# The permutations of the mLSTM gate rows as fp32r products of high and low parts

**Trace summary.** One profiled execution on the slowest core, in us unless ns is written; L12 is line 12 of the kernel. 1 busy time (PEld: TensorE's weight loads), 2 busy tenths in 40 slices (PEclk: granted clock), 3 DMA queues, 4 the chain that ended last, 5 costly groups with the idle time before them and its releaser, 6 DMA issues.

```text
span 1415.2 us, 18858 instructions; the slowest of 8 cores (1409.5 to 1415.2 us)
## 1 busy us (share of the span) xinstructions
PE 1338.8 (95%) x7726; PEld 1153.6 (82%) x7726; DVE 899.0 (64%) x1477; ACT 587.6 (42%) x951; POOL 14.3 (1%) x23
## 2 busy tenths in 40 slices
PE   4799999999999999989989999999999999989998
PEld 2588888888867867877979999989999997656996
DVE  3876666665565255766578777566665446665886
ACT  4322223222234353314454444344444445465775
POOL 0000000000000020000000000000000000000000
PEclk8999999999999999999999999999999999999999
DMA  9676867677675310000356665654444444363793
GB/s 299 225 254 220 259 217 266 196 247 256 226 249 196 129 34 1 1 8 1 127 186 245 218 249 180 208 191 144 150 153 138 137 163 163 119 216 118 251 342 108
DMA packets 50400, 250.91 MB, mean 177 GB/s; under 512 B 6473, under 2 KB 9097, under 8 KB 33161
## 3 DMA queue, kind: packets, MB, share of 16 engines
q1 hardware_dynamic: 50313, 249.69, 51.8%
HBM read 248.54 MB, written 1.13 MB: 176 GB/s over the span
## 4 chain that ended last, share of the span: by engine, by line
PE 84%; DVE 10%; ACT 4%; issue 1%; DMA 1%; DVEq 0%; SPq 0%; ACTq 0%
PE ps L1425 56%; PE ps L1521 4%; PE ps L1491 3%; PE ps L1480 3%; PE ps L1438 2%; PE ps L1858 2%; PE ps L1466 2%; DVE w_lo L324 1%; PE ps L1567 1%; DVE first_cols L890 1%; ACT w_hi L316 1%; PE ps L1696 1%; DVE prob L1194 1%; PE ps L1742 1%; PE ps L1934 1%
## 5 line engine op out<-in xcount | busy, mean ns | idle before, releaser
L324 DVE TENSOR_TENSOR w_lo<-w_raw,w_hi 128x1024 fp32r<-128x1024 f32 (+2 forms) x296 | 317.8, 1113 | 299.5 <-ACT w_hi L316 298.9
L316 ACT CAST w_hi<-w_raw 128x1024 fp32r<-128x1024 f32 (+2 forms) x296 | 270.5, 960 | 477.2 <-PE ps L1425 412.9
L1425 PE MATMUL ps<-hx_hi,w_hi 128*128 128x310 f32 (+2 forms) x1000 | 334.0, 334 | 3.1 <-DVE w_lo L324 3.1
L1425 PE MATMUL ps<-hx_lo,w_hi 128*128 128x310 f32 (+2 forms) x1000 | 333.9, 334 | 0.0
L1425 PE MATMUL ps<-hx_hi,w_lo 128*128 128x310 f32 (+2 forms) x1000 | 333.8, 334 | 0.0
L1425 PEld LDWEIGHTS ps<-hx_hi,w_hi 128*128 128x128 f32 x1000 | 188.5, 189 | 18.8 <-issue 2.1
L1425 PEld LDWEIGHTS ps<-hx_hi,w_lo 128*128 128x128 f32 x1000 | 188.7, 189 | 14.8
L1425 PEld LDWEIGHTS ps<-hx_lo,w_hi 128*128 128x128 f32 x1000 | 188.6, 189 | 14.9
L890 DVE SCALAR_TENSOR_TENSOR ada_ring<-ada_ring,cond 128x1024 f32<-128x1024 f32 x128 | 152.4, 1221 | 48.3 <-DMA ada_ring<-in_ada_w 48.1
L1425 PE MATMUL ps<-hh_hi,w_hi 128*128 128x308 f32 (+1 forms) x528 | 176.6, 334 | 1.4 <-DVE hh_lo L1048 1.4
L1425 PE MATMUL ps<-hh_hi,w_lo 128*128 128x308 f32 (+1 forms) x528 | 176.4, 334 | 0.0
(11 more groups left out here) (323 smaller groups left out, 1912.2 us busy)
## 6 DMA issues: line engine op xcount, KB each, us to landing
w_raw<-in_ffn_gu SPq DMA_DIRECT2D x66, 1024.0 KB, 5.7
ada_ring<-in_ada_w SPq DMA_DIRECT2D x128, 512.0 KB, 6.4
w_raw<-in_ffn_dn SPq DMA_DIRECT2D x48, 704.0 KB, 4.7
more_raw<-in_last_gu SPq DMA_DIRECT2D x15, 1024.0 KB, 9.3
first_cols<-in_ada_first SPq DMA_DIRECT2D x8, 1024.0 KB, 26.2
w_raw<-in_even_in SPq DMA_DIRECT2D x8, 1024.0 KB, 7.6
w_raw<-in_last_gu SPq DMA_DIRECT2D x7, 1024.0 KB, 8.2
w_raw<-in_odd_in SPq DMA_DIRECT2D x6, 1024.0 KB, 5.3
```

What stands on the lines that cost most here:

```text
L316: nc.scalar.copy(w_hi[:, c % SPLIT, part], raw(c)[:, part]).then_inc(hi_done, 1)
L324: nc.vector.tensor_tensor(w_lo[:, c % SPLIT, part], raw(c)[:, part], w_hi[:, c % SPLIT, part], ALU.subtract).then_inc(lo_done, 1)
L1425: ins = nc.tensor.matmul(out, w, a[:, k0 + t, 0:n], start=first and t == 0 and w is wh and a is hi, stop=last and t == tiles - 1 and w is wl)
```

**Starting point.**

| What | Before |
|---|---|
| Time, median of 2 runs (lowest to highest) | 1473.43 us (1416.69 to 1530.17) |
| Profiled execution, own time | 1416.95 us |
| Its span, slowest core (all cores) | 1415.2 us (1409.5 to 1415.2) |
| PE / DVE / ACT / POOL busy | 95% / 64% / 42% / 1% |
| Mean granted TensorE clock, eight cores | 0.987 to 0.995 |
| PE's share of the chain of waits | 84% |

**Computes.**

```python
def even_mixer(h, w_in, g_qa, g_kva, w_qb, w_kvb, gate_b, g_mout, w_out,
               ctx_ckv=None, ctx_krope=None, m_state=None, rope=None):
...
    q_a, kv_a, k_rope, mq, mk, mv, mo, mg = jnp.split(h @ w_in, EVEN_SPLIT_IDX, axis=-1)
...
    gates = jnp.transpose((mg + gate_b).astype(jnp.float32).reshape(bsz, t_len, 4, M_HEADS), (2, 0, 3, 1))
    h_f, cf, nf_, mf = mlstm_scan(mqh, mkh, mvh, gates[0], jax.nn.log_sigmoid(gates[1]),
                                  c0[:, 0], n0[:, 0], m0[:, 0])
...
def mlstm_scan(q, k, v, log_i, log_f, c0, n0, m0):
...
        bcum = jnp.cumsum(lf, axis=-1)
        dmat = jnp.where(causal, bcum[..., :, None] - bcum[..., None, :] + li[..., None, :], NEG)
        inter = m[..., None] + bcum
        mt = jnp.maximum(inter, dmat.max(-1))
```

**Patch.** The two permutations are converted in place by GpSimd to fp32r. The transposed gates are kept as a high part (ACT) and a low part (the rest, DVE), in a stationary tile of 100 columns that holds the columns 0 to 63 and again, from 64, the columns shifted by 4: one product gives both gate sets, in rows 0 to 35 and 64 to 99 of one PSUM bank. `nat` is likewise split into a high and a low part. For the columns both parts stand side by side as the moving operand and DVE adds the two results; for the rows of M they are added up in PSUM. Two key products move ahead of the wait for `nat`, the rows of M move to bank 5, and the fourth `q_nope` product waits for the low part of `stack`. Cut to its core:

```diff
@@ -183,11 +183,17 @@
             with ExitStack() as part:
-                pm = esb("pm", [P, SB, T], F32, part)
-                row_n, row_w, row_f, row_a, row_m = (esb(n, [P, T], F32, part) for n in ("row_n", "row_w", "row_f", "row_a", "row_m"))
+                pm = esb("pm", [P, SB, T], F32R, part)
+                row_n, row_w = (esb(n, [P, T], F32, part) for n in ("row_n", "row_w"))
+                pm_t = esb("pm_t", [P, SB, T], F32R, part)
+                nat = esb("nat", [P, SB, 2, 4, GROWS], F32R, part)
+                row_f, row_a, row_m = (esb(n, [P, T], F32, part) for n in ("row_f", "row_a", "row_m"))
                 lsq = row_a
-                gt, nat = esb("gt", [P, SB, 40], F32, part), esb("nat", [P, SB, 4, GROWS], F32, part)
-                pm_t = esb("pm_t", [P, SB, T], F32, part)
+                gt_hi, gt_lo = (esb(n, [P, SB, 64 + GROWS], F32R, part) for n in ("gt_hi", "gt_lo"))
+            with ExitStack() as part:
+                pm_f = esb("pm_f", [P, SB, T], F32, part)
+                esb("rows_place", [P, 2, T], F32, part)
+                pm_t_f = esb("pm_t_f", [P, SB, T], F32, part)
             with ExitStack() as part:
@@ -464,6 +471,11 @@
 
+            pool.wait_ge(mix_loaded, 16 * 9)
+            nc.gpsimd.tensor_copy(pm[:], pm_f[:]).then_inc(pm_ready, 1)
+            pool.wait_ge(pm_ready, 1)
+            nc.gpsimd.tensor_copy(pm_t[:], pm_t_f[:]).then_inc(pm_ready, 1)
+            pool.wait_ge(pm_ready, 2)
             pool.wait_ge(const_made, 2)
@@ -660,7 +672,9 @@
                 act.wait_ge(g_turned, 1)
-                nc.scalar.copy(gt[:], ps[:, 6, :].rearrange("p (s g) -> p s g", s=SB)[:, :, 0:40]).then_inc(gt_ready, 1)
+                for own, of in ((slice(0, 64), slice(0, 64)), (slice(64, 64 + GROWS), slice(4, 4 + GROWS))):
+                    ins = nc.scalar.copy(gt_hi[:, :, own], ps[:, 6, :].rearrange("p (s g) -> p s g", s=SB)[:, :, of])
+                ins.then_inc(gt_high, 1)
 
@@ -668,7 +682,7 @@
                 act.wait_ge(rows_set, 1)
-                rows = slice(0, GROWS)
+                rows = slice(64, 64 + GROWS)
                 link(act, act_chain, nc.scalar.activation(row_w[rows], ps[rows, 6, :], ACT.Abs, bias=rows_in[rows, 1:2]))
@@ -682,9 +696,8 @@
                 for j in range(2):
-                    ins = nc.scalar.copy(nat[:, 2 * j:2 * j + 2],
-                                         ps[:, 3 + j, 0:8 * GROWS].rearrange("p (s w g) -> p s w g", s=2, w=4))
-                ins.then_inc(r_nat, 1)
+                    nc.scalar.copy(nat[:, 2 * j:2 * j + 2, 0],
+                                   ps[:, 3 + j, 0:8 * GROWS].rearrange("p (s w g) -> p s w g", s=2, w=4)).then_inc(nat_high, 1)
 
@@ -727,11 +740,10 @@
                 act.wait_ge(r_cols, 1)
-                nc.scalar.copy(acol[:], ps[:, 6, 0:SB * GROWS].rearrange("p (s g) -> p s g", s=SB))
-                nc.scalar.activation(ecol[0:TB], ps[0:TB, 6, SB * GROWS:SB * GROWS + 6 * GROWS].rearrange(
-                    "p (b w g) -> p b w g", b=3, w=2), ACT.Exp)
                 link(act, act_chain, nc.scalar.copy(stack[:], zero_col[:, 0:1].broadcast_to((P, W))))
-                nc.scalar.copy(stack[0:GROWS], ps[0:GROWS, 7, 0:W]).then_inc(r_hi, 1)
+                nc.scalar.copy(stack[0:GROWS], ps[0:GROWS, 5, 0:W])
+                act.wait_ge(r_sums, 1)
+                nc.scalar.activation(ecol[0:TB], ecol[0:TB], ACT.Exp).then_inc(r_hi, 1)
                 weights_of(0)
@@ -1126,12 +1138,18 @@
                                                op0=ALU.mult, op1=ALU.mult).then_inc(lora_ready, 1)
+                dve.wait_ge(gt_high, 1)
+                for own, of in ((slice(0, 64), slice(0, 64)), (slice(64, 64 + GROWS), slice(4, 4 + GROWS))):
+                    ins = nc.vector.tensor_tensor(gt_lo[:, :, own], ps[:, 6, :].rearrange("p (s g) -> p s g", s=SB)[:, :, of],
+                                                  gt_hi[:, :, own].bitcast(F32), ALU.subtract)
+                ins.then_inc(gt_ready, 1)
                 split_lo(dve, c + 7)
...
                 dve.wait_ge(cont_loaded, 16)
-                link(dve, dve_chain, nc.vector.tensor_scalar(row_n[rows], ps[rows, 6, :], rows_in[rows, 1:2], 0.0, ALU.add, ALU.min))
-                link(dve, dve_chain, nc.vector.tensor_tensor(row_n[rows], row_n[rows], row_w[rows], ALU.subtract))
+                far = slice(64, 64 + GROWS)
+                link(dve, dve_chain, nc.vector.tensor_scalar(row_n[far], ps[far, 6, :], rows_in[far, 1:2], 0.0, ALU.add, ALU.min))
+                link(dve, dve_chain, nc.vector.tensor_tensor(row_n[rows], row_n[far], row_w[far], ALU.subtract))
 
@@ -1140,7 +1158,7 @@
                 link(dve, dve_chain, ins)
-                link(dve, dve_chain, nc.vector.scalar_tensor_tensor(out=row_a[rows], in0=ps[rows, 7, :], scalar=rows_in[rows, 0:1],
+                link(dve, dve_chain, nc.vector.scalar_tensor_tensor(out=row_a[rows], in0=ps[rows, 6, :], scalar=rows_in[rows, 0:1],
                                                                     in1=row_f[rows], op0=ALU.add, op1=ALU.subtract))
@@ -1158,6 +1176,12 @@
                 nc.vector.tensor_tensor(krr[rr, PAST:], krr[rr, PAST:], tmp[rr, 0], ALU.add).then_inc(kr_ready, 1)
+                for j in range(2):
+                    dve.wait_ge(nat_high, j + 1)
+                    ins = nc.vector.tensor_tensor(nat[:, 2 * j:2 * j + 2, 1],
+                                                  ps[:, 3 + j, 0:8 * GROWS].rearrange("p (s w g) -> p s w g", s=2, w=4),
+                                                  nat[:, 2 * j:2 * j + 2, 0].bitcast(F32), ALU.subtract)
+                ins.then_inc(r_nat, 1)
             def dve_mla():
@@ -1205,8 +1229,15 @@
                 peaks(0)
+                dve.wait_ge(r_cols, 1)
+                a_sums = ps[:, 6, 0:2 * SB * GROWS].rearrange("p (s y g) -> p s y g", s=SB, y=2)
+                e_sums = ps[0:TB, 7, 0:12 * GROWS].rearrange("p (b y g) -> p b y g", b=3, y=2)
+                for to, sums in ((acol[:], a_sums), (ecol[0:TB].rearrange("p b w g -> p b (w g)"), e_sums)):
+                    link(dve, dve_chain, nc.vector.tensor_copy(to, sums[:, :, 0]))
+                    ins = nc.vector.tensor_tensor(to, to, sums[:, :, 1], ALU.add)
+                ins.then_inc(r_sums, 1)
                 dve.wait_ge(r_hi, 1)
-                nc.vector.tensor_tensor(stack[64:64 + GROWS], ps[0:GROWS, 7, 0:W], stack[0:GROWS].bitcast(F32),
+                nc.vector.tensor_tensor(stack[64:64 + GROWS], ps[0:GROWS, 5, 0:W], stack[0:GROWS].bitcast(F32),
                                         ALU.subtract).then_inc(r_stack, 1)
@@ -1661,10 +1692,11 @@
                 pe.wait_ge(mix_loaded, 16 * 9)
-                for bank, at in ((7, 0), (6, 4)):
-                    for j in range(SB):
-                        ins = nc.tensor.matmul(ps[0:GROWS, bank, :], gt[:, j, at:at + GROWS], pm[:, j, :], start=j == 0,
-                                               stop=j == SB - 1)
+                pe.wait_ge(pm_ready, 2)
+                for j in range(SB):
+                    for gt in (gt_hi, gt_lo):
+                        ins = nc.tensor.matmul(ps[0:64 + GROWS, 6, :], gt[:, j], pm[:, j, :], start=j == 0 and gt is gt_hi,
+                                               stop=j == SB - 1 and gt is gt_lo)
                 ins.then_inc(g_rows, 1)
@@ -1714,17 +1746,20 @@
                         for j in range(SB):
-                            nc.tensor.matmul(ps[:, 6, b * GROWS:(b + 1) * GROWS], pm_t[:, j, b * P:(b + 1) * P], nat[:, j, 0, :],
+                            nc.tensor.matmul(ps[:, 6, 2 * b * GROWS:2 * (b + 1) * GROWS], pm_t[:, j, b * P:(b + 1) * P], nat[:, j, :, 0, :],
                                              start=j == 0, stop=j == SB - 1)
...
                     for b in range(3):
-                        at = (SB + 2 * b) * GROWS
                         for j in range(SB):
-                            nc.tensor.matmul(ps[0:TB, 6, at:at + 2 * GROWS], pm_t[:, j, b * TB:(b + 1) * TB],
-                                             nat[:, j, 1:3, :].rearrange("p w g -> p (w g)"), start=j == 0, stop=j == SB - 1)
+                            nc.tensor.matmul(ps[0:TB, 7, 4 * b * GROWS:4 * (b + 1) * GROWS], pm_t[:, j, b * TB:(b + 1) * TB],
+                                             nat[:, j, :, 1:3, :].rearrange("p y w g -> p y (w g)"), start=j == 0, stop=j == SB - 1)
+
+                def m_rows():
                     for j in range(SB):
-                        ins = nc.tensor.matmul(ps[0:GROWS, 7, 0:W], nat[:, j, 3, :], pm_t[:, j, 0:W], start=j == 0, stop=j == SB - 1)
+                        for y in range(2):
+                            ins = nc.tensor.matmul(ps[0:GROWS, 5, 0:W], nat[:, j, y, 3, :], pm_t[:, j, 0:W], start=j == 0 and y == 0,
+                                                   stop=j == SB - 1 and y == 1)
                     ins.then_inc(r_cols, 1)
@@ -1765,12 +1800,12 @@
                 q_nope(0)
```

(16 more changed lines are left out.)

**Predicted.** The prediction took PE, back to back in the chain of waits, as the bound unless another engine's wait replaces it. 2.96 + 3.7 - 0.3 = 6.4 us less of 1416.95 gave 1410.5 us, range 1406.5 to 1415.5.

**Outcome.** Run time went down by 0.52%.

| What | Before | After |
|---|---|---|
| Time, median of the runs | 1417.00 us (8 runs) | 1409.73 us (9 runs) |
| Ratio, with its 95% interval | 1 | 0.9948 (0.9937 to 0.9959) |
| Profiled execution, own time | 1416.95 us | 1409.08 us |
| Span of the slowest core (all cores) | 1415.2 us (1409.5 to 1415.2) | 1407.3 us (1402.3 to 1407.3) |
| PE / DVE / ACT / POOL busy, slowest core | 95% / 64% / 42% / 1% | 94% / 64% / 42% / 1% |

The kernel became 7.3 us faster, by the interval 5.8 to 8.9 us; the ratio leaves out one far slower execution of each kernel, 1530.17 and 1442.83 us. It was 482.40 to 548.22 us before, and every term of the change lies in it.

The account below looks back on a forecast made before the run.

Parts of the forecast that it names:

- The size and the place: Where the change acts, PE runs back to back, so PE time removed counts: 6.4 us less of 1416.95 us.
- The gate rows: Gate-row products: 6.99 us become 1.86 us, but PE waits about 2.2 us for the v_m copies; gain 2.96 us.
- The columns: Column and M-row products, 3.54, 2.17 and 2.23 us, become 1.8, 1.3 and 1.1 us: 3.7 us less.
- What was given back: Between last permutation product and stack's low part, four small DVE operations and an exponential replace four ACT operations: 0.3 us more.
- the low part of `nat`: The later subtraction for nat fits behind the two key products moved ahead of it.
- The room of GpSimd: GpSimd's two matrix conversions have over 50 us of room, as the matrices landed near 436 us.
- The way to slower: Behind PE's new 2 us hole the clock falls to 1.2 GHz and 16.74 us of products take twice as long: 1427 us.
- The rest: The rest of the program is unchanged and follows PE, so the gain reaches the end, perhaps less a little.

**Why the prediction was right.**

**The size and the place.** The prediction was 1410.5 us, from 6.4 us less than 1416.95; measured were 1409.73 us, and 6.45 us less in the stretch of the program that holds the whole change, from the second block of 48 mLSTM value products to the two key products behind the last latent values. The main cause is that the permutations take less of PE's time, where PE worked without a break and everything waited for it: from 6.99 to 1.8 us for the gate rows and from 7.94 to 3.97 us for the columns. Each half alone, on cores with an undisturbed clock, shortened the stretch from 65.82 us, by 2.8 us for the gate rows and by 3.6 us for the columns, and the two add up to what the change does.

**The gate rows.** The prediction said that PE loses 5.1 us of work but the kernel gains only 2.96 us, since the next products wait until ACT has copied the mLSTM values out of PSUM (`v_m`). The trace after the change shows 2.90 us and PE idle for 2.25 us (said: about 2.2). Letting ACT copy `v_m` before its cast took the idle time down to 0.31 us and another 1.9 us off the stretch; the same edit in the kernel before changed nothing (65.82 us). So the copies were the cut-off, and only behind short gate rows. In one reason the prediction was wrong: it had the copies start when the product ahead of the gate rows ends. Before the change that product ended at 493.60 us and the copies started at 495.58 us, with ACT's 1.99 us cast of the next weight chunk between them. As the sum took the end of the copies from their row, the cast was in it unseen; but the cast is nearly the whole of PE's idle time, and the reason as it stands leaves out the 1.9 us that ACT's order was worth.

**The columns.** The prediction took 0.11 us for a short fp32r product and 0.14 us for one of 312 columns. The 16, 12 and 8 products took 1.71, 1.08 and 1.18 us, so 0.107, 0.090 and 0.148 us each, and 3.97 us were saved where 3.7 had been said. Most of the miss is the twelve, each of which took 0.02 us less than said.

**What was given back.** Said were 0.3 us for the four small DVE operations and the exponential that now stand between the last permutation product and the low part of `stack`; measured were 0.34 us up to the key products. 0.10 us more went into the 72 products behind the idle time, which the sum did not have. That the low part of `nat` would be ready behind two key products held: from 495.57 to 527.80 us PE had no break. The miss of 0.27 us in the columns and those of 0.06, 0.04 and 0.10 us elsewhere point opposite ways, so that 6.4 came as near to 6.45 as it did is partly luck.

**The room of GpSimd.** The prediction said that GpSimd's conversions of the two matrices have over 50 us of room. They do, as far as PE's use of the matrices goes. It did not see that they meet VectorE: an operation of DVE grew from 0.75 to 2.38 us beside them. No cost of that is seen: with the conversions moved 37 us later the kernel took 1410.67 us, no less than 1409.73 us, though on another occasion, so that about a microsecond stays open. The step was right in its result and incomplete in its reason.

**The way to slower.** The prediction feared that the new idle time lets the granted clock fall to 1.2 GHz for all of the products behind it, which would cost 16.7 us. On core 0 of the profiled execution, the slowest one, it did fall, but for a fraction of that time: the 72 products took 18.26 us there for 16.84 us on core 7, 1.4 us more. The event came and its price was put twelve times too high; that the idle time brings it about is suggested, not shown, as the part on the hardware says.

**The rest.** The medians differ by 7.3 us, the stretch and the sum by 6.4, and the interval, 5.8 to 8.9 us, holds both. The prediction let the gain of the stretch go one to one into the slowest core. The cores do not bear that out: those with a mean granted clock of 0.994 or more spanned 1409.5 to 1411.1 us in the profiled execution before (three cores), and a median of 1403.85 us after the change (32 cores in ten executions), some 6 us less; those at 0.986 to 0.991 spanned 1411.3 to 1415.2 us before (five cores, median 1414.9) and a median of 1406.0 us after (43 cores), some 9 us less. The slowest core was one of the second kind in the profiled execution before and in nine of ten executions after. So the cores' clock has a part in the 7.3 us, and that it came within 0.8 us of the forecast is partly luck. What made the second kind gain more is not shown. One candidate is seen: before the change two of eight cores lost 1.7 us to a fall of the clock inside the stretch, and with fp32r columns none did.

**What to carry to other kernels.**

Where a product of one engine becomes short, look for the wait that stood finished behind it: the gain ends there, and moving that work (here ACT's copies before its cast) may be worth as much as the next saving in the product itself. Of two savings in one stretch, cost each against that end before building both; fp32r parts alone reached it, and of the 1.9 us that the shared stationary tile takes off PE's work no more than 0.1 us was left. To judge a few microseconds when clocks differ by chip and by run, compare one stretch between two fixed instructions on cores at the same granted clock, not the whole kernel's median.

**What the runs showed of the hardware.**

**A cast on GpSimd and two-input operations on DVE take turns.** The changed kernel on core 0, timeline of DVE and then of GpSimd:

```profile
434.58 0.75 DVE L979 SCALAR_TENSOR_TENSOR hx_lo<-xsq,mods,hx_hi 128x512 fp32r<-128x512 f32 x1
435.24 2.38 DVE L1000 SCALAR_TENSOR_TENSOR xsq<-xT,mods,rstd 128x512 f32<-128x512 f32 x1
437.54 2.38 DVE L979 SCALAR_TENSOR_TENSOR hx_lo<-xsq,mods,hx_hi 128x512 fp32r<-128x512 f32 x1
```

```profile
435.15 1.93 POOL L475 CAST pm<-pm_f 128x2048 fp32r<-128x2048 f32 x1 [434.69 <-DMA state<-in_state]
437.14 2.24 POOL L477 CAST pm_t<-pm_t_f 128x2048 fp32r<-128x2048 f32 x1
```

Each of these two DVE operations took 1.6 us longer, beside conversions of 1.93 and 2.24 us. On core 7 DVE first went on at 0.75 us an operation while GpSimd waited, and only DVE's last two operations of the series took longer, 3.05 us together for 1.62 us on core 0:

```profile
434.24 5.72 POOL L475 CAST pm<-pm_f 128x2048 fp32r<-128x2048 f32 x1 [433.79 <-DMA state<-in_state]
```

The Trainium skill, page "SBUF — State Buffer", section "Who interferes with whom", says that a DVE instruction with two SBUF inputs contends with a GpSimd instruction that reads SBUF, that the shared port pair is an exclusive lock, and that the order of issue decides who blocks. The traces agree: `xT` and `rstd` are two SBUF inputs, and what grew first was DVE's operation on core 0, where GpSimd had started before it (435.15 against 435.24 us), and GpSimd's on core 7, where DVE had (434.15 against 434.24 us).

**The clock fell behind a hole of 2.25 us, and not always.** The changed kernel on core 0, in stretches (from and to, length, busy us of PE, its weight loads, DVE, ACT and POOL with their counts, granted clock, DMA share, GB/s):

```profile
494.00:497.00 3.00, 0.75 (x4) 0.29 (x3) 2.28 (x2) 2.98 (x6) 0.00 (x0) 0.93 0.20 71
497.00:499.00 2.00, 2.00 (x5) 1.41 (x6) 0.07 (x1) 1.91 (x4) 0.00 (x0) 0.50 0.00 0
499.00:501.00 2.00, 2.00 (x8) 1.38 (x7) 1.93 (x3) 2.00 (x1) 0.00 (x0) 0.75 0.03 8
```

0.50 is the lower level, 1.2 GHz. In the profiled executions of the three kernels with the full hole (the changed one, the one in which only the gate rows are in fp32r, and the changed one with the conversions moved) the 72 products behind it took 18.26 to 18.38 us on 4 of 24 cores. Where the hole was at most 0.39 us, none of 30 cores at full clock took more than 16.92 us. Four of 24 against none of 30 suggests that the hole brings it about; it does not show it.

**It also fell while PE was busy without a break.** The kernel in which only the gate rows are in fp32r, core 1, the same view. The short fp32 products of the columns, 36 wide, ran from 521.27 to 524.81 us, and the latent scores follow:

```profile
523.00:525.00 2.00, 2.00 (x20) 2.00 (x20) 0.00 (x0) 0.57 (x2) 0.00 (x0) 1.00 0.03 8
525.00:527.00 2.00, 2.00 (x12) 2.00 (x11) 0.00 (x0) 0.00 (x0) 0.00 (x0) 0.62 0.00 0
527.00:529.00 2.00, 2.00 (x6) 1.42 (x5) 1.13 (x1) 0.00 (x0) 0.00 (x0) 0.53 0.00 0
```

PE is busy all the time and the clock still halves: the scores took 2.52 us for 1.67, and the stretch 64.77 us for 63.00. With fp32 columns this came on 8 of 18 cores at otherwise full clock, with fp32r columns on none of 36. Why it falls there was not tested.

**Behind the fp32 gate rows the granted clock went to 0.81.** The kernel in which only the columns are in fp32r, on chip 14, core 0, the same view; the fp32 gate rows ended at 498.65 us:

```profile
500.00:504.00 4.00, 4.00 (x19) 2.88 (x18) 3.09 (x4) 2.92 (x3) 0.92 (x1) 1.00 0.00 0
504.00:510.00 6.00, 6.00 (x26) 4.42 (x25) 5.81 (x8) 2.65 (x3) 1.26 (x1) 0.88 0.00 0
510.00:520.00 10.00, 10.00 (x48) 7.05 (x47) 3.18 (x5) 3.87 (x7) 2.02 (x5) 0.81 0.33 111
...
640.00:660.00 20.00, 19.09 (x115) 15.91 (x116) 11.86 (x32) 6.78 (x17) 0.00 (x0) 0.81 0.00 1
660.00:700.00 40.00, 37.80 (x275) 34.07 (x273) 23.50 (x66) 15.94 (x54) 0.00 (x0) 0.97 0.20 61
```

It stayed at 0.81 for some 160 us. The other chip, number 1, left no trace of such a kernel, only mean clocks of the same size. On these chips a core with a mean clock of 0.972 or less was there in all 56 executions of the three kernels that keep the gate rows in fp32 (the one before, the same with the copies first, and the one with only the columns in fp32r), none of which took under 1429 us; and 19 of the 22 executions of the four kernels with fp32r gate rows took under 1418 us at a mean clock of 0.986 or more on every core. For the kernel with only the gate rows in fp32r against the kernel before this made a ratio of 0.9871 (0.9857 to 0.9884), far more than the 2.8 us of its stretch. It was absent from both profiled executions of the result above, and seven of the eight times of the kernel before there, 1415.5 to 1417.7 us, leave no room for it, so it is no part of that result. That the fp32 products bring it about is suggested by which kernels show it, not shown by a test of its own. The Trainium skill, page "TensorE: Matmul & The Clock Gate", section "Seeing it yourself", tells of a limit on peak current that takes a whole die to 13/16 of the clock, which is 0.8125, once a third core on it starts dense products. The traces agree with the number, 0.81; all eight cores had been at 1.00 with PE busy for hundreds of microseconds before it, so dense products alone did not bring it here. Nor do they agree on the whole die: in the kernel before with the copies first, cores 6 and 7 ran at 0.79 to 0.80 from 510 to 600 us while cores 4 and 5 of the same die stayed at 1.00.
